# Low halves of the second block's projection weights made on VectorE instead of GpSimd

**Profiler page.** The page is one execution under the profiler, slowest core; times in us unless marked ns, Lnnn a source line. Parts: engine busy times, 40 slices in busy tenths (PEclk is TensorE's granted clock), DMA queues, the critical chain, the costliest instruction groups (busy, mean ns, idle before and its releaser), DMA issues.

```text
span 1005.8 us, 13926 instructions
## 1 busy us (share of the span) xinstructions
PE 919.6 (91%) x5510; PEld 805.7 (80%) x5510; DVE 608.4 (60%) x940; ACT 480.6 (48%) x844; POOL 181.6 (18%) x169
## 2 busy tenths in 40 slices
PE   4978879989989999999999999987888999999997
PEld 3966778678867989999878778877766879999996
DVE  3568865557457856676776744465448775354554
ACT  5653434446436744445554354664436564242431
POOL 2015512100002000000013245751513010000000
PEclk9989999999999999999999999999989999999999
DMA  9522432225425535546544453343224555446451
GB/s 290 197 96 97 148 121 85 84 93 181 166 89 185 207 126 174 204 158 212 181 162 161 154 197 105 114 160 136 84 84 167 168 196 194 146 156 211 166 167 42
DMA packets 93051, 152.56 MB, mean 152 GB/s; under 512 B 2133, under 2 KB 52555, under 8 KB 92731
## 3 DMA queue, kind: packets, MB, share of 16 engines
q1 hardware_dynamic: 92493, 151.04, 43.7%
q0 software_dynamic: 256, 0.26, 0.3%
q10 hardware_dynamic: 238, 0.37, 0.1%
HBM read 150.61 MB, written 1.05 MB: 151 GB/s over the span
## 4 chain that ended last, share of the span: by engine, by line
PE 69%; DVE 15%; ACT 7%; issue 4%; DMA 3%; POOL 1%; SPq 0%; ACTq 0%; DVEq 0%; POOLq 0%
PE ps L552 60%; DVE sb_wlo L1905 3%; DMA sb_ring<-in_w_in 3%; ACT sb_whi L1420 2%; PE ps L842 2%; DVE sb_b L2348 1%; PE ps L818 1%; PE ps L743 1%; DVE sb_probs L2153 1%; ACT sb_probs L1594 1%; ACT sb_b L1518 1%; DVE lent8lo L1905 1%; PE ps L649 1%; DVE lent9lo L1905 1%; PE ps L685 1%
## 5 line engine op out<-in xcount | busy, mean ns | idle before, releaser
L1905 DVE TENSOR_TENSOR sb_wlo<-sb_ring,sb_whi 128x1024 fp32r<-128x1024 f32 (+2 forms) x135 | 167.1, 1258 | 135.1 <-ACT sb_whi L1420 134.3
L1420 ACT ACTIVATE sb_whi<-sb_ring 128x1024 fp32r<-128x1024 f32 (+2 forms) x169 | 172.7, 1043 | 102.3 <-PE ps L552 95.3
L552 PE MATMUL ps<-sb_whi,sb_tbhi 128*128 128x512 f32 (+2 forms) x296 | 116.4, 393 | 3.3 <-DVE sb_wlo L1905 2.2
L552 PE MATMUL ps<-sb_whi,sb_tblo 128*128 128x512 f32 (+2 forms) x296 | 114.0, 385 | 0.0
L552 PE MATMUL ps<-sb_wlo,sb_tbhi 128*128 128x512 f32 (+2 forms) x296 | 113.8, 385 | 0.0
L1282 POOL TENSOR_TENSOR sb_st<-sb_st 128x1 f32<-128x1 f32 x14 | 4.1, 293 | 489.1 <-ACT sb_probs L1653 489.1
L1292 POOL TENSOR_TENSOR sb_wlo<-sb_ring,sb_whi 128x1024 fp32r<-128x1024 f32 (+1 forms) x34 | 77.5, 2290 | 71.7 <-ACT sb_whi L1420 71.7
L552 PE MATMUL ps<-sb_whi,sb_tahi 128*128 128x512 f32 (+1 forms) x180 | 69.5, 386 | 0.8 <-DVE sb_wlo L1905 0.6
L552 PEld LDWEIGHTS ps<-sb_whi,sb_tbhi 128*128 128x128 f32 x296 | 56.0, 189 | 15.9 <-DVE sb_wlo L1905 3.5
L552 PE MATMUL ps<-sb_tahi,sb_whi 128*128 128x256 f32 x216 | 63.3, 293 | 4.7 <-DVE sb_wlo L1905 3.2
L552 PE MATMUL ps<-sb_whi,sb_talo 128*128 128x512 f32 (+1 forms) x180 | 67.5, 375 | 0.0
(11 more groups left out here) (367 smaller groups left out, 2491.2 us busy)
## 6 DMA issues: line engine op xcount, KB each, us to landing
sb_ring<-in_w_in SPq DMA_DIRECT2D x15, 2048.0 KB, 7.9
sb_ring<-in_w_up SPq DMA_DIRECT2D x22, 1024.0 KB, 5.2
sb_ring<-in_w_down SPq DMA_DIRECT2D x11, 1024.0 KB, 7.2
sb_ring<-in_w_ffn_gate SPq DMA_DIRECT2D x11, 1024.0 KB, 5.3
sb_ring<-in_w_ffn_up SPq DMA_DIRECT2D x11, 1024.0 KB, 5.4
sb_ring<-in_w_ffn_down SPq DMA_DIRECT2D x11, 1024.0 KB, 7.4
sb_ring<-in_w_xkv SPq DMA_DIRECT2D x4, 2048.0 KB, 8.1
sb_ring<-in_w_out SPq DMA_DIRECT2D x2, 2048.0 KB, 8.6
```

The source lines that it names most:

```text
L552: mm = pe.matmul(o, l[a_], r[b_], start=(start and n == 0), stop=(stop and n == 2), skip_group_check=not check)
L1420: act.activation(piece_pair(m)[0], src, ACT.Copy).then_inc(s("hi_done"), 1)
L1905: dve.tensor_tensor(low, pieces[m][1], high.bitcast(F32), ALU.subtract).then_inc(s("lo_dve"), 1)
```

**Starting point.**

- time, median of 3 runs: 1011.09 us (1010.35 to 1017.18)
- profiled execution: 1007.97 us, span 1005.8 us
- TensorE busy: 919.6 us (91%)
- VectorE busy: 608.4 us (60%), 940 instructions
- ScalarE busy: 480.6 us (48%)
- GpSimd busy: 181.6 us (18%), 169 instructions
- low halves on VectorE, L1905: 135, 167.1 us busy
- low halves on GpSimd, L1292: 34, 77.5 us busy
- chain that ended last: PE 69%, DVE 15%, ACT 7%, POOL 1%

**Computes.**

```python
h = rms_norm(x, ln_mix_pre[l])
z = h @ w_in[l]
qa, ka, va, cq, ckv, k_rope, g_a, g_b = jnp.split(z, offs, axis=-1)
...
o1 = chunk_causal_attention(q1, k1, va, da_scale)
o2 = chunk_causal_attention(q2, k2, va, da_scale)
oa = o1 - lam.astype(o1.dtype) * o2
oa = rms_norm(oa, da_subln[l]) * (1.0 - lambda_init)
y_a = merge_heads(oa) @ w_proj_a[l]
cq = rms_norm(cq, q_a_norm[l])
qb = split_heads(cq @ w_uq[l], MLA_HEADS)
...
ob = chunk_causal_attention(qb_full, kb_full, vb, MLA_QK_DIM ** -0.5)
y_b = merge_heads(ob) @ w_proj_b[l]
merged = jax.nn.sigmoid(g_a) * y_a + jax.nn.sigmoid(g_b) * y_b
```

**Modification.** The list of chunks whose low halves GpSimd makes shrinks from nine names to one. The 30 pieces of the other eight (16 of the gates, 6 of `uq`, 8 of `w_proj_a_2`) go to VectorE, in the places that its `ahead` gives them. Nothing else is changed: `ahead` on VectorE skips what isn't its own, so it needs no edit.

```diff
-        POOL_LO = ("xkv2", "ga0", "ga1", "gb0", "gb1", "uq0", "uq1", "w_proj_a_20", "w_proj_a_21")
+        POOL_LO = ("xkv2",)
...
                 if name == ("qr", 0, 0):
-                    for chunk_name in ("ga0", "ga1", "gb0", "gb1"):
-                        split_lo(chunk_name)
-                    split_lo("uq0")
                     rstd_oa(0)
-                    split_lo("uq1", 0, 2)
-                if name == ("qr", 1, 0):
-                    split_lo("uq1", 2)
...
             rstd_oa(1)
-            for name in ("w_proj_a_20", "w_proj_a_21"):
-                split_lo(name)
-
```

**Outcome.** Slower: a run takes 2.0% more time than it did.

The changed kernel takes 1030.84 us (median; 1029.43 to 1032.01), the kernel before 1010.26 us (1008.02 to 1017.18). The ratio is 1.0197, 95% interval 1.0175 to 1.0219: slower by 20.6 us. The profiled execution took 1029.43 us, with a span of 1027.3 us, 21.5 us longer than the one of before.

What follows compares the result with a forecast made beforehand. TensorE was taken to bound 604 to 657 us, VectorE's and ScalarE's softmax steps 657 to 686 us. Losses of 8.5 (gates), 5.5 (`uq`) and 0.8 us (start), minus 0.8 us (second attention), made 14 us: 1025 us, range 1016 to 1034.

Steps and rivals of the forecast that it cites:

- The direction and the size: Whole kernel: slower by 14 us, 1025 us; chance 0.83 of slower by over 1%, 0.14 within 1%, 0.03 faster.
- The wait in the gate stretch: First attention, gates as fill: probabilities ready at 633.3 us, TensorE takes them at 631.14; 2.1 us a pair, 8.5 us for four.
- The `uq` stretch: First attention with `uq` as fill: second maximum delayed, 2.4 us in each of three pairs, less some 2 us; 5.5 us taken.
- The start: Ahead of the first attention: three pieces delay its start by some 0.8 us.
- The second attention: Second attention: the low half comes just in time and a stretched normalisation gets shorter; minus 0.8 us.
- The other side: If TensorE has more slack before needing probabilities, only the normalisation's gain reaches the `uq` stretch's chain: 1008 us; no separate chance.

**Why the forecast held, and where it was mis-sized.**

**The main cause.** In the odd steps of the first attention, with the gates as fill, VectorE now waits to make a low half whose high half ScalarE makes late, because ScalarE first empties a bank that TensorE has yet to fill (it waits 2.52 us for that). Only behind that low half does VectorE normalise the probabilities that TensorE needs next. With the same 30 low halves on VectorE, but the second group of low halves of steps 0 to 12 of the first attention put behind the next step's normalisation and maxima, the kernel took 1010.5 us against 1010.41 us for the kernel before (ratio 1.0002, 0.999 to 1.0015); with them ahead of it, 1030.84 us. So the measured loss hangs on the place, to within the 1.5 us of that interval, and the added VectorE time (35.1 us more of low halves) costs nothing that could be measured. TensorE's trace has the wait: a pause of 2.19 us in a pair of units, ended by the normalisation. Whether the later place would also have sped up the kernel before was not tried.

**The direction and the size.** The forecast was slower, 1025 us, range 1016 to 1034; measured were 1030.84 us. The loss was forecast at 14 us and came out at 20.6 us. The mechanism was right; the sum left out what comes behind each pause of TensorE, and that is most of the difference.

**The wait in the gate stretch, right.** Four pairs of units, those with the gate weights as fill, were to lose 2.1 us each to late probabilities. The pause measured 2.19 us. The 2.8 us from low half to normalised probabilities, read from a place where VectorE already did both, came out as 2.8 us. (The 2.40 us of a low half on GpSimd, which the forecast puts to VectorE's rows, stand in GpSimd's timeline; the figure is right.)

**What came behind the wait, missed.** The four pairs lost 13.1 us and not 8.5 us, and this is the term that was too small. The sum let TensorE go on at full speed after each pause. In the changed kernel, within some 1 us of the end of the pause the granted clock falls to the lower of its two levels (1.2 of 2.4 GHz; 0.50 in the windows of 1 us), and the first 24 matmuls take 7.1 instead of 5.5 us. This came behind three of the four pauses, 1.6 us each. With three of the pauses filled by idle matmuls, the same 24 took 5.49 us at a clock of 1.00, beside the same work of the other engines, and the kernel took 1025.91 us instead of 1030.84 us (the intervals of the two ratios just overlap; the difference of 4.9 us is about three times 1.6 us). The Trainium skill, "TensorE: Matmul & The Clock Gate", Part 1, says that a hardware block sets TensorE's clock by how busy it has been recently, between 1.2 and 2.4 GHz. The traces agree: 0.76 over the 24 matmuls behind a pause of 2.19 us, 1.00 over the same ones in the kernel before, without the pause.

**The `uq` stretch, close.** 5.5 us were forecast for the rest of the first attention, which has `uq` as fill: 2.4 us in each of three pairs, less some 2 us that come back as GpSimd stops (that makes 5.2 us; 5.5 was taken). The trace has 6.1 us. With `uq` and `w_proj_a_2` alone on VectorE, the kernel took 1016.31 us, 5.9 us over before (interval 5.3 to 12.5 us), and this stretch lost some 6 us in its trace; with the gates alone, it took 1024.28 us, 13.9 us over.

**The start, close.** 0.8 us were forecast for the pieces ahead of the attention; 0.6 us were lost there: from the last high half to the first scores it took 4.3 us in all four traces with the gates on VectorE, and 3.7 us in both with them on GpSimd. Another 0.6 us between the profiled executions lie earlier. The start of that high half varies between the six traces from 599.80 to 603.04 us, so these are not put down to the change.

**The second attention, not shown.** A gain of 0.8 us was forecast, from a normalisation that would no longer be stretched (2.58 us for two multiplications before, 0.55 us after). The shortening came, but two low halves of 1.23 and 1.13 us now stand on the same chain, at 724.05 and 729.11 us. At one later head a copy of `y_a` that waits for TensorE stands ahead of a low half, and TensorE waits 0.64 us for the probabilities. Between these two traces the stretch lost 1.1 us. But from the last transposes of the first attention to the start of one and the same low half of the next stage (767.81 us before) it takes 81.3 and 81.9 us in the two traces with `w_proj_a_2` on GpSimd, and 80.1, 82.4, 83.1 and 84.0 us in the four with it on VectorE, so the sign is not settled.

**The other side.** The forecast's way to 1008 us was that only the normalisation's shortening would reach the chain. The shortening was real: VectorE's two multiplications went from 2.73 to 0.54 us once GpSimd was silent. But with the gates as fill, TensorE did not wait for them before either: the probabilities were ready at 628.98 us and its transposes began at 631.14 us. Those 2.73 us (625.46 to 628.19, kernel before) lay beside three low halves of GpSimd, the last of which ended at 627.85 us:

```profile
620.75 7.10 POOL L1292 TENSOR_TENSOR sb_wlo<-sb_ring,sb_whi 128x1024 fp32r<-128x1024 f32 x3 [0.84 <-ACT sb_whi L1420]
```

The Trainium skill, "SBUF — State Buffer", in "SBUF: two separate sides", says that VectorE and GpSimd share a port pair, and that an instruction of either that takes the pair holds it to its end. These rows agree: VectorE's multiplications ended 0.34 us after GpSimd's low half.

**What to carry to other kernels.**

When work moves to a faster engine with idle time, look for what stands behind it in that engine's order, and when its input comes: a 1.23 us instruction cost up to 3.9 us a pair because it waited for a late producer ahead of an urgent result. Put such work behind the urgent result of the next step, which cost nothing measurable here. And price a new pause of TensorE with the clock that it brings down: here 1.6 us on top of 2.2 us.

**What the runs showed of the hardware.**

A pause of TensorE of 2.19 us was followed by some 3.4 us at the lower level of the granted clock (0.50), and this did not begin at once: the first matmuls after the pause were still at full speed, with three starts in 0.54 us (655.52 to 656.06), before they came at 0.43 us each. Nine matmuls of no use in the pause kept the clock at 1.00.

VectorE's low halves of 1.22 to 1.23 us made beside TensorE's matmuls did not slow these: in the kernel with the low halves put later, 24 matmuls took 5.49 us, as before.
